# A decoder trunk on eight cores: the second half of the rotary step moved from GpSimd to VectorE, with three smaller reorderings

**Profiler page.** The page is one execution under the profiler, slowest core; times in us unless marked ns, Lnnn a source line. Parts: engine busy times, 40 slices in busy tenths (PEclk is TensorE's granted clock), DMA queues, the critical chain, the costliest instruction groups (busy, mean ns, idle before and its releaser), DMA issues.

```text
span 2257.6 us, 32525 instructions; the slowest of 8 cores (2243.2 to 2257.6 us)
## 1 busy us (share of the span) xinstructions
PE 2153.3 (95%) x11352; PEld 1000.5 (44%) x11352; DVE 1288.7 (57%) x1868; ACT 857.2 (38%) x1305; POOL 567.6 (25%) x657
## 2 busy tenths in 40 slices
PE   4899999999989999999988999999999899999998
PEld 2344444444444444444444444444444444444443
DVE  2754447774473546776348344677735734468752
ACT  3353226442335224544234422444323442254431
POOL 1111005442121102444212110344422110044420
PEclk9999999999999999999999999999999999999999
DMA  8544345861145433875344534287504354329511
GB/s 200 118 87 75 71 78 95 147 114 29 51 105 95 74 71 57 141 130 103 112 111 100 106 63 81 39 155 126 103 1 96 76 98 84 72 50 164 103 28 57
DMA packets 56720, 206.92 MB, mean 92 GB/s; under 512 B 9584, under 2 KB 9712, under 8 KB 50416
## 3 DMA queue, kind: packets, MB, share of 16 engines
q0 software_dynamic: 31680, 148.91, 37.7%
q1 hardware_dynamic: 24880, 55.92, 8.6%
HBM read 319.68 MB, written 8.39 MB: 145 GB/s over the span
## 4 chain that ended last, share of the span: by engine, by line
PE 84%; DVE 6%; issue 3%; DMA 3%; ACT 2%; SPq 1%; POOL 1%; DVEq 0%; ACTq 0%; POOLq 0%
PE PS L646 25%; PE PS L597 14%; PE PS L695 13%; PE PS L516 7%; PE PS L609 7%; PE PS L625 4%; PE PS L551 3%; PE PS L566 2%; PE PS L409 2%; PE PS L415 2%; DMA X<-x 1%; PE PS L394 1%; DMA arena<-arena 1%; SPq L1409 1%; PE PS L380 1%
## 5 line engine op out<-in xcount | busy, mean ns | idle before, releaser
L646 PE MATMUL PS<-HT,RING 128*128 128x512 bf16 x2816 | 614.4, 380 | 11.7 <-ACT HT L748 5.1
L646 PEld LDWEIGHTS PS<-HT,RING 128*128 128x128 bf16 x2816 | 275.4, 98 | 344.1 <-issue 18.7
L597 PE MATMUL PS<-HT,RING 128*128 128x512 bf16 x1536 | 362.9, 379 | 0.0
L864 ACT ACTIVATE arena<-PS,PVt 128x1024 f32<-128x1024 f32 x176 | 195.6, 1113 | 301.6 <-PE PS L646 301.6
L695 PE MATMUL PS<-arena 128*128 128x512 bf16 x1408 | 307.0, 379 | 0.4 <-POOL arena L1349 0.4
L1167 DVE SCALAR_TENSOR_TENSOR arena<-PS,PVt,arena 128x1023 f32<-128x1023 f32 x176 | 225.7, 1282 | 122.2 <-ACT FH L866 72.6
L1349 POOL TENSOR_TENSOR arena<-arena 128x1024 bf16<-128x1024 f32 x88 | 207.0, 2353 | 349.5 <-DVE arena L1170 172.3
L1131 DVE SCALAR_TENSOR_TENSOR arena<-arena,PS 128x512 f32<-128x512 f32 x192 | 132.1, 688 | 254.7 <-PE PS L609 237.7
L854 ACT ACTIVATE arena<-PS 128x512 f32<-128x512 f32 x192 | 113.7, 596 | 357.1 <-PE PS L597 349.1
L1265 POOL DMA_DIRECT2D RING<-wst x176 | 100.9, 577 | 548.0 <-PE PS L609 463.4
L1170 DVE SCALAR_TENSOR_TENSOR arena<-PS,PVt,arena 128x1022 f32<-128x1022 f32 x176 | 225.6, 1282 | 18.4
(11 more groups left out here) (102 smaller groups left out, 2106.1 us busy)
## 6 DMA issues: line engine op xcount, KB each, us to landing
RING<-wst POOLq DMA_DIRECT2D x112, 512.0 KB, 7.2
RING<-wst POOLq DMA_DIRECT2D x32, 1152.0 KB, 9.7
arena<-wst POOLq DMA_DIRECT2D x44, 512.0 KB, 9.0
arena<-arena SPq DMA_DIRECT2D x256, 65.8 KB, 2.0
RING<-wst POOLq DMA_DIRECT2D x16, 1024.0 KB, 8.9
RING<-wst POOLq DMA_DIRECT2D x16, 768.0 KB, 15.4
X<-x SPq DMA_DIRECT2D x16, 512.0 KB, 5.1
arena<-arena SPq DMA_DIRECT2D x64, 128.0 KB, 3.7
```

The costliest lines, as they stand in the source:

```text
L597: t = pe.e.matmul(PS[:, b, :], lhsT=Wg[:, kc, br * 128:(br + 1) * 128], rhs=HT[:, kc, sl], start=kc == 0, stop=kc == 7)
L646: u = pe.e.matmul(PS[:, at[gv] + pt, :], lhsT=W[:, kc, gv * 128:(gv + 1) * 128], rhs=HT[:, kc, pt * 512:(pt + 1) * 512], start=kc == 0, st ...
L864: a = act.e.activation(out=ACC[j % 2][gv], in_=pair(("up",) + key), func=AF.Copy, scale=PV[:, l, c:c + 1])
```

**Timings so far.**

- time, median of 3 runs: 2258.32 us (2256.56 to 2258.4)
- profiled execution, its own time: 2259.12 us
- span of its slowest core (core 4): 2257.6 us; cores 2243.2 to 2257.6
- TensorE (PE) busy: 2153.3 us, 95%
- VectorE (DVE) busy: 1288.7 us, 57%
- ScalarE (ACT) busy: 857.2 us, 38%
- GpSimd (POOL) busy: 567.6 us, 25%
- chain that ended last: PE 84%, DVE 6%, issue 3%, DMA 3%, ACT 2%
- mean granted TensorE clock: 0.989 on core 4

**Task.**

```python
def rotary(x, pos):                      # x (B,S,H,d)
    half = x.shape[-1] // 2
    inv = ROPE_BASE ** (-jnp.arange(half, dtype=jnp.float32) / half)
    ang = pos.astype(jnp.float32)[:, None] * inv[None, :]
    cos = jnp.cos(ang)[None, :, None, :]
    sin = jnp.sin(ang)[None, :, None, :]
    x1, x2 = x[..., :half], x[..., half:]
    return jnp.concatenate([x1 * cos - x2 * sin, x2 * cos + x1 * sin], axis=-1)
...
    for l in range(DEPTH):               # DEPTH 2; x is (8, 2048, 1024) float32
        h = rmsnorm(x, norm_mix_pre[l])
        proj = h @ w_in[l].astype(dt)
        (q, k, v, g_ret, sc_b, sc_c, sc_x, cf_a, cf_b, gate_logits) = jnp.split(proj, split_idx, axis=-1)

        qh = rotary(q.astype(jnp.float32).reshape(B, S, RET_HEADS, RET_QK_DIM), pos)
        kh = rotary(k.astype(jnp.float32).reshape(B, S, RET_HEADS, RET_QK_DIM), pos) * (RET_QK_DIM ** -0.5)
        vh = v.astype(jnp.float32).reshape(B, S, RET_HEADS, RET_V_DIM)
        o = head_groupnorm(retention_chunkwise(qh, kh, vh)).reshape(B, S, MIX_WIDTH).astype(dt)
        y_ret = (jax.nn.silu(g_ret) * o) @ w_ret_out[l].astype(dt)

        u = causal_dwconv(sc_c * sc_x, sc_conv_w[l])
        y_sc = (sc_b * u) @ w_sc_out[l].astype(dt)

        glu = cf_a * jax.nn.sigmoid(cf_b)
        c = causal_dwconv(glu, cf_conv_w[l], cf_conv_b[l])
        c = jax.nn.silu(layernorm(c, cf_ln_g[l], cf_ln_b[l]))
        y_cf = c @ w_cf_out[l].astype(dt)

        gates = jax.nn.sigmoid(gate_logits).reshape(B, S, N_BRANCH, D)
        merged = gates[:, :, 0] * y_ret + gates[:, :, 1] * y_sc + gates[:, :, 2] * y_cf
        x = x + rmsnorm(merged @ w_o[l].astype(dt), norm_mix_post[l])

        h = rmsnorm(x, norm_ffn_pre[l])
        up = causal_dwconv(h @ w_up[l].astype(dt), ffn_conv_w[l])
        gate, val = jnp.split(up, 2, axis=-1)
        f = (jax.nn.silu(gate) * val) @ w_down[l].astype(dt)
        x = x + rmsnorm(f, norm_ffn_post[l])
```

**Modification.** Both multiplies and the sum of the second rotation half are now VectorE's. They are split over the chunks 1 to 3 (k's two products behind chunk 1, k's sum and q's cosines behind chunk 2, q's sines and sum behind chunk 3); `decay` goes behind `ret_front` of the chunks 0 and 4, and the `cf_taps` calls move one chunk later. SyncE issues k's exchange of the second half ahead of the first group of shifted copies and q's ahead of the second group, where both stood ahead of the second group. The transposes of the last gated chunk go behind the last 31-tap convolution, on TensorE and on ScalarE. At the start, GpSimd issues the first weight load behind the first tile's norm, not ahead of it.

```diff
...
@@ -500,8 +500,8 @@
                 for name in ("v", "g"):
                     ret_mm.note(("block", block_no[(s, name)]))
                 cf_conv(s, 2)
+                cf_conv(s, 3)
                 ret_tail(s, 7)
-                cf_conv(s, 3)
                 banks.size = 8
 
             def sc_front(s, j):
@@ -950,7 +950,6 @@
 
             def cosine(s, which, pt):
 
-
                 key = (s, which, pt)
                 w = 0 if which == "k" else 1
                 dve.wait_ge(rope_in[pt], s)
@@ -960,22 +959,23 @@
 
             def sine(s, which, pt):
                 key = (s, which, pt)
-                w, dst = (0, KT) if which == "k" else (1, QT)
-                cols = slice(pt * 512, (pt + 1) * 512)
+                w = 0 if which == "k" else 1
                 dve.wait_ge(rope_in[pt], s)
                 dve.wait_ge(px_in[w], (s, pt))
                 dve.e.tensor_tensor(out=PX[w], in0=PX[w], in1=ROPE[pt][:, 1, :].unsqueeze(1).to_broadcast([128, 2, 512]), op=ALU.mult
                                     ).then_inc(qk_dve.h, qk_dve.inc(key + (1,)))
+
+            def rotated(s, which, pt):
+                key = (s, which, pt)
+                w, dst = (0, KT) if which == "k" else (1, QT)
+                cols = slice(pt * 512, (pt + 1) * 512)
                 dve.wait_ge(qk_dve, key + (1,))
-                if pt == 1:
-                    dve.wait_ge(qk_pool, key)
                 dve.e.tensor_tensor(out=dst[:, :, cols], in0=PR[w], in1=PX[w], op=ALU.add
                                     ).then_inc(qk_dve.h, qk_dve.inc((s, "rope", which, pt)))
 
             def decay(s, pt):
 
                 cols = slice(pt * 512, (pt + 1) * 512)
-                dve.wait_ge(cst_in, "cst")
                 dve.wait_ge(qk_dve, (s, "rope", "q", pt))
                 xi = CST[:, C_XI:C_XI + 256].rearrange("p (c n) -> p c n", n=128)
                 dve.e.tensor_tensor(out=QXT[:, :, cols].rearrange("p c (r n) -> p c r n", n=128),
@@ -987,6 +987,7 @@
                 l, hf = s % 2, s // 2
                 n = hf * 8 + i
                 k = (s, i)
+                dve.wait_ge(cst_in, "cst")
                 dve.wait_ge(ret_mm, k + ("kt",))
                 dve.wait_ge(ret_mm, (s, i - 2, "kv"))
                 dve.e.tensor_tensor(out=KZ[i % 2], in0=bank_b(("kt",) + k)[:, 0:256], in1=zsfull, op=ALU.mult
@@ -1191,16 +1192,19 @@
                     cf_front(s, 0, 0)
                 cosine(s, "k", 0)
                 sine(s, "k", 0)
+                rotated(s, "k", 0)
                 if s > 0:
                     cf_front(s, 0, 0)
                 cosine(s, "q", 0)
                 sine(s, "q", 0)
-                decay(s, 0)
+                rotated(s, "q", 0)
                 for i in range(8):
                     if i == 0:
                         cf_front(s, 0, 1)
                         cf_front(s, 1, 0)
                     ret_front(s, i)
+                    if i % 4 == 0:
+                        decay(s, i // 4)
                     if i >= 1:
                         ret_gate(s, i - 1)
                     if 1 <= i <= 5:
@@ -1209,16 +1213,20 @@
                     ret_state(s, i)
                     ret_shift(s, i)
                     if i == 1:
+                        cosine(s, "k", 1)
                         sine(s, "k", 1)
                     elif i == 2:
+                        rotated(s, "k", 1)
+                        cosine(s, "q", 1)
+                    elif i == 3:
                         sine(s, "q", 1)
-                    elif i == 3:
-                        decay(s, 1)
+                        rotated(s, "q", 1)
+                    elif i == 4:
                         cf_taps(s, 0, 0)
-                    elif i == 4:
+                    elif i == 5:
                         cf_taps(s, 1, 1)
                         cf_taps(s, 2, 2)
-                    elif i == 5:
+                    elif i == 6:
                         cf_taps(s, 3, 3)
                 ret_gate(s, 7)
                 ln_var(s)
@@ -1299,28 +1307,19 @@
                 if s < NS:
                     root_x((s, sub, 7))
 
-            def cosine(s, which, pt):
-                w = 0 if which == "k" else 1
-                pool.wait_ge(rope_in[pt], s)
-                pool.wait_ge(px_in[w], (s, pt))
-                pool.e.tensor_tensor(out=PR[w], in0=PR[w], in1=ROPE[pt][:, 0, :].unsqueeze(1).to_broadcast([128, 2, 512]), op=ALU.mult
-                                     ).then_inc(qk_pool.h, qk_pool.inc((s, which, pt)))
-
             pool.e.memset(HALF[:], -0.5).then_inc(ret_pool.h, ret_pool.inc("half"))
             pool.wait_ge(ret_pool, "half")
             for t in range(8):
-                if t == 0 or t >= 2:
+                root_x((0, "m", t))
+                if t < 6:
                     load_after(-1, 1)
-                root_x((0, "m", t))
             load_after(-1)
             for s in range(NS):
                 for i in range(8):
                     if i == 1:
                         load_after(block_no[(s, "k")])
-                        cosine(s, "k", 1)
                     elif i == 2:
                         load_after(block_no[(s, "q")])
-                        cosine(s, "q", 1)
                     pool.wait_ge(ret_dve, (s, i, "mv"))
                     root(SM[:, 4:8], SM[:, 20:28].rearrange("p (h t) -> p h t", t=2)[:, :, 1], 4, ret_pool, (s, i, "rstd"))
                 for b in range(block_no[(s, "cf0")], block_no[(s, "cf3")] + 1):
@@ -1397,9 +1396,8 @@
                     rope(0, 1)
                     sp.e.dma_start(out=PV[:], in_=pv_d).then_inc(pv_in.h, pv_in.inc("pv", 16))
                 for j in range(4):
-                    if j == 1:
-                        exchange(s, "k", 1)
-                        exchange(s, "q", 1)
+                    if j < 2:
+                        exchange(s, ("k", "q")[j], 1)
                     if j == 2:
                         sp.wait_ge(pre_dve, (s, "m", 7, "hn"))
                         gains(s, "f")
```

More of the change, by code:

```diff
@@ L336, in build @@
         up_dve = Sem(nc, "up_dve")
-        qk_pool, pre_pool, post_pool, ret_pool, up_pool = Sem(nc, "qk_pool"), Sem(nc, "pre_pool"), Sem(nc, "post_pool"), Sem(nc, "ret_pool"), Sem(nc, "up_pool")
+        pre_pool, post_pool, ret_pool, up_pool = Sem(nc, "pre_pool"), Sem(nc, "post_pool"), Sem(nc, "ret_pool"), Sem(nc, "up_pool")
         sems = [id_in, cst_in, pv_in, wd_in, gpost_in, gpre_in, *x_in, *rope_in, *ring_in, *out_sent, *sh_in, *px_in,
@@ L342, in build @@
                 cst_dve, pre_dve, qk_dve, ret_dve, sc_dve, cf_dve, ln_dve, mrg_dve, post_dve, up_dve,
-                qk_pool, pre_pool, post_pool, ret_pool, up_pool, ln_pool]
+                pre_pool, post_pool, ret_pool, up_pool, ln_pool]
         banks = Banks((cst_in, "none"))
```

**Outcome.** Change in run time: -0.39%.

The changed kernel takes 2249.83 us (median of 5 runs) beside 2258.4 us for the kernel before: ratio 0.9961, interval 0.9945 to 0.9977, or 8.8 us off 2258.4 where 22 were forecast. The time lies above the forecast range of 2224 to 2249 us. The profiled execution took 2249.81 us. In some executions of a kernel the cores of one die, or of both, show a lower granted clock and the time is longer (2534.49 us once here); ratios and intervals leave these out, while the medians in microseconds count them, so gains are read from the ratios.

The account below looks back on a forecast made before the run. TensorE was taken to bound the kernel, so only its waits could be won; 14 (rotation) + 7 (last transposes) + 1 (start) = 22 us off 2258.3 gave 2236 us, between 2224 and 2249, faster with chance 0.9.

Parts of the forecast that it names:

- The old stall goes: Retention stage: with GpSimd's multiplies gone, the third chunk's output product moves from 644.3 to about 640 us, 4.5 us won.
- The new wait: Fifth chunk's scores, right behind the later end of q's rotation: estimated to wait two VectorE steps, 2.4 us.
- the premise that only time in which TensorE waits can be won: Whole kernel: TensorE bounds it, so a gain can come only from time in which TensorE waits; no size of its own.
- the rotation's part: Retention stages: 4.5 us won, 2.4 lost to a wait, about 1.5 given back; net 3.5 a stage, 14 in all.
- The slower paths: q's exchange behind sixteen shifted copies, 10.40 us too late in each stage: about 2278 us; chance of slower 0.05.
- The last transposes behind the last convolution: Last gated tile: the convolution fills a 2.1 us wait per stage, then ScalarE limits; 1.8 counted, 7 us in all.
- The later first weights: Kernel start: first tiles of x land sooner, but the last tile bounds; 1 us won of the 17.2 us wait.

**Why the forecast was too large.**

**The main cause of the measured outcome: the new order ends q's rotation so late that the fifth chunk's scores wait 3.5 to 3.9 us for it in each stage, and TensorE's clock is down behind that wait.** The stall that the change removed came back, nearly as costly, two chunks later: in the mean of the eight cores the changed kernel was 15.9 us ahead of the kernel before at the third chunk's output product, over the four stages, and 2.2 us at the fifth's. With VectorE's steps regrouped so that the rotation of k and of q ends one chunk sooner, and nothing else altered, the kernel took 2235.36 us (0.9895 of the kernel before, interval 0.9882 to 0.9908) where the changed kernel took 2249.83 (0.9961, interval 0.9945 to 0.9977): 14.5 us, or 3.6 a stage.

**The old stall goes: right.** The forecast said that taking the cosines from GpSimd frees the small steps of VectorE that ran beside them, and that the third chunk's output product (the masked scores times v) would start 4.5 us sooner in a stage. In the second stage, on the slowest core of each kernel, the cast behind the state fell from 3.31 us to 0.63, the product's wait from 3.42 to 0.47, and its start moved from 644.30 to 637.90. Of those 6.4 us, 1.9 had been won ahead of this point (k's projection of the second 512 tokens started at 614.16, not 616.05), which leaves 4.5; the mean of all cores and stages is 4.0. The Trainium skill, "SBUF — State Buffer", section "SBUF: two separate sides", says that a VectorE operation in a two-port mode, or with two inputs in SBUF, and a GpSimd operation take turns at a shared pair of ports, which one of them holds for a whole instruction. The trace agrees so far that the cast is short once GpSimd's 2.35 us multiply is gone; which ports it waited for, and whether this cast ran in such a mode, no run here shows.

**The new wait: named, but too small.** The forecast put the wait of the fifth chunk's scores for q's rotation at two VectorE steps, 2.4 us a stage. It was 3.50 in the second stage, and 14.4 over all four, on the slowest core. TensorE was ready for the scores at about 650.7 us; VectorE had the 0.60 us cast and the 0.16 us step on the norm still to do, and only then the two steps, from 651.55 to 654.1. A wait is counted from where the waiting engine is ready, not from where the last two steps begin.

**The step that failed: the clock behind the new wait.** The forecast began from the premise that only time in which TensorE waits can be won. It did credit the removed stall with the slow matmuls behind it (1.5 us a stage, with some smaller waits), but it gave the new wait none. In the changed kernel the 16 matmuls right behind it took 6.23 us on core 6 in the second stage, where they take 3.62; the granted clock was 0.50 of full speed, which is 1.2 of 2.4 GHz, in the 3.0 us that followed. Over four stages and eight cores 29 of 32 such waits, of 2.8 to 3.9 us, were followed by 4.8 to 6.4 us for those 16, and three were followed by 3.6, full speed. In the mean the wait was 3.5 us and the 16 matmuls took 5.3, so the new wait cost 5.2 us a stage, 6.1 in the second stage of core 6, in place of 2.4. The Trainium skill, "TensorE: Matmul & The Clock Gate", Part 1, says that the array runs at half its clock after idling and at the full clock once it is busy; the trace agrees, with 0.50 behind the wait and 1.00 in the nine busy microseconds ahead of it.

With the rotation's part alone the kernel took 0.9979 of the kernel before (0.9969 to 0.999), 4.7 us off, where the forecast had 14. That is the term that was missized, and 2.8 us too little for the new wait in each of four stages, 11 us, covers the 9.3 us missing there.

**The slower paths: neither came.** The forecast named q's exchange, issued behind sixteen shifted copies, as the way to a slower time. It was issued from 633.74 to 636.31 us in the second stage of core 6, and VectorE, which needs it for q's sines at 651.55, stood idle for it in no stage of any core. Nor was VectorE's room the limit. Had VectorE had no room for the two more multiplies, ending q sooner would only have moved the wait. It did make the output products of the third and fourth chunk wait, 1.79 and 1.06 us, but the matmuls behind them ran at full clock on all cores, 1.89 us for eight. TensorE's waits at scores and output products fell only from 17.9 to 13.2 us, while the mean granted clock of both dies rose from 0.992 to 0.996, which is about 9 us of 2240. By this estimate some two thirds of what that regrouping won was clock, not waiting.

**The last transposes behind the last convolution: right in mechanism, and in size partly by luck.** The forecast was 7 us, 1.8 of the 2.1 us wait in each stage; done alone, this edit gave 0.9964 (0.9943 to 0.9985), 8.1 us. The wait is filled and ScalarE becomes the limit, as forecast, but it takes back more: the matmuls of the layer norm's mean wait 2.9 and 2.6 us in two of the stages, released by ScalarE's copy of the moved transposes, where they waited 1.6 and 1.5. So the waits give 5.3 us, 1.3 a stage. In the mean of the cores the stretch from a stage's last output product to the next branch's projection fell by 7.0 us over the four stages; what lies beyond the waits is clock, which the forecast did not count here: 18 of 32 convolutions behind the old wait had taken 5.0 to 5.3 us, not 3.64.

**The later first weights: most likely wrong in sign.** The forecast counted 1 us won, since the first tiles of x would land sooner. They did: ScalarE's squares of the second tile, with which its norm begins, start at 15.4 us in the mean of the cores, not 19.4. The 17.2 us wait that the forecast took its 1 us from is TensorE's wait for the first tile, on the slowest core, and it fell to 15.5. But GpSimd issues each next weight load when a tile's norm is done, so those loads moved ahead too, to 17.3 and 19.7 us on core 6 where they had been at 22.05 and 24.25 us on core 4, while x's later tiles were still under way. The last tile's squares started 6.0 us later in the mean, at 44.7 us, and ScalarE copies k for its exchange only behind them. With only the first load put back the kernel took 0.9946 (0.9934 to 0.9958), about 3 us less than the change, and the last tile's squares started at 39.2 us again and the first scores at 61.5, not 63.5. The two intervals overlap, so the times alone do not show the sign. That the weights took the tiles' share of the transfers is read from the order of issues; no run isolates it.

The parts measured one by one, 4.7 and 8.1 us won and some 3 lost, come to 9 to 10 us, beside 8.8 for the whole change.

**What to carry to other kernels.**

Where a step is moved to a later slot, find the engine that needs it and take the time from when that engine is ready: everything still queued ahead of the step counts, not the step alone. In this kernel one wait of 3.5 us on TensorE cost 5 to 6 us, and two waits of 1.8 and 1.1 us, nine microseconds apart, cost no more than themselves; so here VectorE's work was better spread over two short waits than left in one long one. Price a new wait as the old one is priced, with the matmuls behind it. A load that is issued when an earlier transfer has been used moves with that transfer: ask what it will then compete with.

**What the runs showed of the hardware that was not expected.**

The cost of a wait in clock varied from core to core for the same wait. After the kernel before's 2.1 to 2.2 us wait for the last gated tile, 14 of 32 convolutions on TensorE ran at full speed (3.64 us) and the other 18 took 5.0 to 5.3 us; with the rotation's part alone, which left that wait as it was, 4 of 32 ran at full speed. After the changed kernel's waits of 2.8 to 3.9 us, 3 of 32 groups ran at full speed, and after the 64 waits of 1.1 to 1.8 us with q ended sooner, all did. It is one reason why equal cores of one execution of the changed kernel differ: the four groups behind the new waits took 25.0 us on core 6 and 19.3 on core 4, which is 5.7 of the 11.0 us between their spans of 2248.3 and 2237.3 us.
